# Attention steps moved ahead of the last two projection chunks, with the value tiles cleared in two parts

### Which function is being tuned?

```
for l in range(2):
    h = rmsnorm(x, norm_mix_g[l])
    qa, ka, va, qb, kb, vb, ga, gb = split(h @ w_in[l])
    qa, ka, qb, kb = per-head rmsnorm of each
    ya = dilated windows (128,1), (512,4), (2048,16) over 8 heads, softmaxes joined by their denominators
    yb = windowed attention of +-128 tokens, 8 query heads, 2 key heads, a sink per head
    x += (sigmoid(ga) * (ya @ W_A) + sigmoid(gb) * (yb @ W_B)) @ W_out
    x += SwiGLU(rmsnorm(x))
    x += sigmoid(rmsnorm(x) @ W_pg) * (p[l] @ W_pp)
```

### Which lines change?

The first pair's projections of chunks 2 and 3 are no longer done before the first step. They form a list (`opening`) that stands ahead of the other fill, and the pair's first four steps (query block 0 of both heads) each take 4.5 us of it; what is left is drained before the fifth step. In the first layer the norm of chunk 3 moves into that list too, in both layers its second half does. A step waits for the projections that it reads and no longer for all of the pair's. The border of the value tiles is cleared in two parts: the 17 tiles of the first pattern, and the other 36; in the second layer the first part is done earlier, behind a `down` product. For that the space of two later weights moves in the buffer G. In the first layer's start, the queue that loads x writes the tables to DRAM and reads the first one back between chunks 1 and 2 of x, and reads the other three after the first value tiles.

```diff
+                    own = three(2 * c + u, 0, k1, q1, v1, o1, lambda j: [f"vt1{(4 * Q + j) // 4}"], 0, g)
+                    for st in own:
+                        st["unit"] = 2 * min(Q + 1, 3) + 1
+                    steps += own
...
-        def clear_vt(gate, l):
-            put("clrvt", gate=gate)
-            clr_vt[l] = tick("clr", 6)
+        def clear_vt(gate, l, part):
+            put("clrvt", gate=gate, part=part)
+            clr_vt[l][part] = tick("clr", 4)
...
+            def first_units(n, l, banks, stat):
+                return [q_unit(l, ("A", l, 0), 0, 512, 0, n, banks, stat), k_unit(l, ("A", l, 0), 128, 512, 0, n, banks, stat),
+                        v_unit(l, ("A", l, 0), 0, 2 * n, banks), v_unit(l, ("A", l, 0), 0, 2 * n + 1, banks)]
+
             def upfront(n, l):
-                run_all(weave([q_unit(l, ("A", l, 0), 0, 512, 0, n, bank8, bank8), k_unit(l, ("A", l, 0), 128, 512, 0, n, bank8, bank8),
-                               v_unit(l, ("A", l, 0), 0, 2 * n, bank8), v_unit(l, ("A", l, 0), 0, 2 * n + 1, bank8)]))
+                run_all(weave(first_units(n, l, bank8, bank8)))
 
             if l == 0:
-                clear_vt(None, 0)
-                for n in range(NTC):
+                clear_vt(None, 0, 0)
+                clear_vt(None, 0, 1)
+                for n in range(3):
                     norm_a(n, False)
                     norm_b(0, 0, n, False)
-                    if n == 0:
-                        clear_x(0, 0)
-                    if n == 1:
-                        clear_x(1, 0)
+                    if n < 2:
+                        clear_x(n, 0)
                     if n >= 1:
                         upfront(n - 1, 0)
-                flips(2)
-                upfront(3, 0)
+                vt_loads(0, ("q", 0), None, clr_vt[0][0])
+                vt_loads(0, ("q", 1), None, clr_vt[0][0])
                 flips(0)
-                wissue(1, ("c_e0", 16))
-                wissue(2, ("c_e3", 16))
-                f3 = flips(3)
-                clear_kb([f3["dve"], ("c_f0", 16), ("c_f1", 16), ("c_f2", 16), ("c_f3", 16)], 0)
-            wdone(("A", l, 0))
+                put("tables")
...
-            wdone(("A", l, 0))
...
-            for part in [("q", q) for q in range(4)] + [("r", r) for r in range(4)]:
-                vt_loads(0, part, None, clr_vt[l])
...
+            up2 = first_units(2, l, dbank, sbank)
+            up3 = first_units(3, l, dbank, sbank)
+
+            def chunk3(l=l):
+                if l > 0:
+                    region_at[3] = xs_at[3]
+                norm_b(l, 0, 3, False, dbank)
+
+            def rest_of_tables():
+                flips(2)
+                flips(1)
+                f3 = flips(3)
+                wissue(1, ("xl31", 16))
+                wissue(2, ("c_e3", 16))
+                clear_kb([f3["dve"], ("c_f0", 16), ("c_f1", 16), ("c_f2", 16), ("c_f3", 16)], 0)
+
+            def vt_rest(l=l):
+                vt_loads(0, ("q", 3), None, clr_vt[l][0])
+                for r in range(4):
+                    vt_loads(0, ("r", r), None, clr_vt[l][1])
+            opening = weave(up2[:2])
+            if l == 0:
+                opening.append((0.0, lambda: norm_a(3, False)))
+            opening += weave(up2[2:]) + [(0.0, lambda l=l: vt_loads(0, ("q", 2), None, clr_vt[l][0])), (1.73, chunk3)] + weave(up3)
+            opening.append((0.0, vt_rest))
+            if l == 0:
+                opening.append((0.0, rest_of_tables))
+            opening.append((0.0, lambda l=l: wdone(("A", l, 0))))
...
-                    st["fill"] = (tot - 4.0) / 35.0 if c == 0 else tot / 37.0
+                    st["fill"] = tot / 35.0 if c == 0 else tot / 37.0
                     st["pair"] = (l, c)
                 if c == 0:
-                    ps_[1]["fill"] = ps_[2]["fill"] = 2.5
+                    for st in ps_[:4]:
+                        st["fill"] = OPEN_FILL
+
+                    def opened():
+                        while opening_left[0]:
+                            fill.q.popleft()[1]()
+                    ps_[4]["pre"] = opened
 
                 def pre(c=c):
                     fill.drain()
+                    if c == 0:
+                        opening_left[0] = 1
+                        fill.add(opening + [(0.0, lambda: opening_left.__setitem__(0, 0))])
                     fill.add(segs[c])
...
+            if not last_layer:
+                clear_vt(d1, l + 1, 0)
...
-            clear_vt(pp_gate[0], l + 1)
+            clear_vt(pp_gate[0], l + 1, 1)
             clear_kb([pp_gate[0]], l + 1)
-            upfront(2, l + 1)
-            norm_b(l + 1, 0, 3, False)
-            region_at[3] = xs_at[3]
-            upfront(3, l + 1)
+            vt_loads(0, ("q", 0), None, clr_vt[l + 1][0])
+            vt_loads(0, ("q", 1), None, clr_vt[l + 1][0])
...
-                        if new(pair_units[l_][c_][-1]["done"]):
-                            e.wait_ge(*at(pair_units[l_][c_][-1]["done"]))
+                        u = pair_units[l_][c_][st["unit"]]
+                        if new(u["done"]):
+                            e.wait_ge(*at(u["done"]))
...
+                    t0_, t1_ = ((0, 17), (17, 53))[it["part"]]
+                    zero = (((U0, 0, 1), (U1, 16, 17)), ((U0, 17, 21), (U1, 33, 37)))[it["part"]]
                     for f0 in (0, 192):
                         if after():
                             e.wait_ge(sem["clr"], done[0] - 1)
-                        e.memset(vt[:, :, f0:f0 + 64], 1.0).then_inc(sem["clr"], 1)
-                    for sl, t0, t1 in ((U0, 0, 1), (U1, 16, 17), (U0, 17, 21), (U1, 33, 37)):
+                        e.memset(vt[:, t0_:t1_, f0:f0 + 64], 1.0).then_inc(sem["clr"], 1)
+                    for sl, t0, t1 in zero:
...
+            x_in(0)
+            x_in(1)
+            for i in (0, 2, 1, 3):
+                table_out(i)
+            table_in(0)
+            x_in(2)
+            x_in(3)
             for it in plan:
                 kind = it["kind"]
-                if kind == "vfin":
+                if kind == "tables":
+                    table_in(2)
+                    table_in(1)
+                    e.wait_ge(sem["full3"], 1)
+                    table_in(3)
```

More of the change, by code:

```diff
@@ L176, in build @@
         hid = Gv(0, 45056, BF16).rearrange("p (n f t) -> p n f t", n=4, f=11)
-        ppT = Gv(0, 8192, BF16).rearrange("p (c t) -> p c t", c=2)
-        WPP = Gv(11264, 4096, BF16).rearrange("p (k n) -> p k n", k=2)
+        ppT = Gv(14336, 8192, BF16).rearrange("p (c t) -> p c t", c=2)
+        WPP = Gv(10240, 4096, BF16).rearrange("p (k n) -> p k n", k=2)
         Emat = Gv(27136, 8192, F32)
@@ L328, in norm_a, with norm_b @@
             squares[n] = put("nsq", n=n, pair=pair, x=x_at[n], h=h_gate[n], sq=[tick("nsq"), tick("nsq")], sum=tick("npair") if pair else None)
-        def norm_b(l, gcol, n, pair=True):
+        def norm_b(l, gcol, n, pair=True, banks=bank8):
             ri = rot("scr", range(4))
@@ L335, in norm_b @@
             put("norm", n=n, col=l * NVL + gcol, c0=4 if pair else 0, ready=src["sum"] if pair else src["sq"][1],
-                bank=take(bank8()), ri=ri, gate=scr_gate[ri], rs=tick("rs"), hn=h_at[n])
+                bank=take(banks()), ri=ri, gate=scr_gate[ri], rs=tick("rs"), hn=h_at[n])
             scr_gate[ri] = ("hn", h_at[n] + 8)
@@ L497, in build @@
         LOGS = 3
+        OPEN_FILL = 4.5
         MERGE_B = 12
@@ L571, in v1 @@
                         return vt[:, 4 * Q + j, vcol(u)]
-                    steps += three(2 * c + u, 0, k1, q1, v1, o1, lambda j: [f"vt1{(4 * Q + j) // 4}"], 0, g)
+                    own = three(2 * c + u, 0, k1, q1, v1, o1, lambda j: [f"vt1{(4 * Q + j) // 4}"], 0, g)
+                    for st in own:
+                        st["unit"] = 2 * min(Q + 1, 3) + 1
+                    steps += own
                     def post(g, u=u, Q=Q):
@@ L605, in v2 @@
                         return vt[:, 17 + 4 * j + r4, vcol(u)]
+                    steps[-1]["unit"] = 7
                     steps += three(h, 256, k2, q2, v2, o2, lambda j: [f"vt2{r4}"], 1, g)
+                    steps[-1]["unit"] = steps[-2]["unit"] = 7
                     def post(g, u=u, r4=r4, d=den):
@@ L867, in build @@
         clr_x = [[None, None] for _ in range(n_layers)]
-        clr_vt, clr_kb = [None] * n_layers, [None] * n_layers
+        clr_vt, clr_kb = [[None, None] for _ in range(n_layers)], [None] * n_layers
         def clear_x(n, l):
@@ L883, in flips @@
             it = put("flip", which=which)
-            it["act"] = tick("flipa", 1 if which == 2 else 2) if which in (0, 2) else None
+            it["act"] = tick("flipa", 3 - which) if which in (1, 2) else None
             it["dve"] = tick("flipv", 2 if which == 0 else 1) if which in (0, 3) else None
@@ L941, in build @@
             fill = Fill()
+            opening_left = [0]
             steps = []
@@ L945, in hook @@
                     if c < 3:
```

(27 more changed lines are left out.)

### What does the profiler show before the change?

The page is one execution under the profiler, slowest core; times in us unless marked ns, Lnnn a source line. Parts: engine busy times, 40 slices in busy tenths (PEclk is TensorE's granted clock), DMA queues, the critical chain, the costliest instruction groups (busy, mean ns, idle before and its releaser), DMA issues.

```text
span 2197.3 us, 33595 instructions; the slowest of 8 cores (2189.4 to 2197.3 us)
## 1 busy us (share of the span) xinstructions
PE 2070.3 (94%) x10912; PEld 1016.3 (46%) x10912; DVE 1160.8 (53%) x1963; ACT 938.9 (43%) x1523; POOL 179.7 (8%) x193
## 2 busy tenths in 40 slices
PE   5888889999999999999988887999999999999998
PEld 1565543444444444444446555444444444444443
DVE  3788888655511221125866888886544113211376
ACT  4688888433311001113656888874423110011232
POOL 4110000110010001000130100001100100010000
PEclk9999999999999999999999999999999999999999
DMA  8651314592663304431253413237653721162103
GB/s 229 109 71 30 59 20 59 120 149 39 97 83 38 39 1 59 62 39 29 82 126 73 56 33 50 39 59 142 117 85 41 101 39 20 13 88 30 31 28 134
DMA packets 226753, 149.23 MB, mean 68 GB/s; under 512 B 88667, under 2 KB 204539, under 8 KB 226555
## 3 DMA queue, kind: packets, MB, share of 16 engines
q0 software_dynamic: 143920, 85.01, 30.2%
q1 hardware_dynamic: 82668, 62.09, 9.5%
HBM read 211.07 MB, written 21.00 MB: 106 GB/s over the span
## 4 chain that ended last, share of the span: by engine, by line
PE 85%; ACT 6%; issue 4%; DVE 3%; DMA 2%; ACTq 0%; POOL 0%; DVEq 0%; SPq 0%; POOLq 0%
PE ps L1281 28%; PE ps L1186 15%; PE ps L1294 14%; PE ps L1267 5%; PE ps L1256 5%; PE ps L1306 4%; PE ps L1227 4%; PE ps L1245 4%; PE ps L1197 2%; ACT YP L1382 2%; DMA ring<-w_in 2%; PE ps L1176 1%; PE ps L1315 1%; PE ps L1207 1%; ACT scr L1372 1%
## 5 line engine op out<-in xcount | busy, mean ns | idle before, releaser
L1281 PE MATMUL ps<-hT,ring 128*128 128x512 bf16 x2816 | 608.8, 379 | 0.0
L1186 PE MATMUL ps<-hT,ring 128*128 128x512 bf16 x1856 | 487.4, 384 | 10.2 <-DMA ring<-w_in 6.6
L1281 PEld LDWEIGHTS ps<-hT,ring 128*128 128x128 bf16 x2816 | 275.6, 98 | 332.2
L1414 ACT ACTIVATE scr<-ps 128x512 f32<-128x512 f32 x176 | 95.5, 595 | 629.9 <-PE ps L1281 629.8
L1585 DVE TENSOR_TENSOR G<-ps,scr 128x512 bf16<-128x512 f32 x176 | 113.4, 686 | 465.6 <-PE ps L1281 465.6
L1382 ACT ACTIVATE YP<-ps 128x512 bf16<-128x512 f32 x504 | 290.1, 591 | 100.0 <-PE ps L1227 94.5
L1294 PE MATMUL ps<-G,YP 128*128 128x512 bf16 x1408 | 305.2, 379 | 0.0
L1186 PEld LDWEIGHTS ps<-hT,ring 128*128 128x128 bf16 x1856 | 181.7, 99 | 179.7 <-issue 22.4
L1498 DVE TENSOR_TENSOR YP<-YP,Ebuf 128x512 bf16<-128x512 bf16 x504 | 203.2, 419 | 38.5 <-ACT YP L1382 35.2
L1245 PE MATMUL ps<-YP,G 128*128 128x128 bf16 (+2 forms) x1080 | 195.5, 270 | 29.5 <-DVE YP L1498 11.6
L1294 PEld LDWEIGHTS ps<-G,YP 128*128 128x128 bf16 x1408 | 137.7, 98 | 166.2
(11 more groups left out here) (92 smaller groups left out, 1885.7 us busy)
## 6 DMA issues: line engine op xcount, KB each, us to landing
X<-x SPq DMA_DIRECT2D x16, 1024.0 KB, 14.1
ring<-w_in POOLq DMA_DIRECT2D x26, 512.0 KB, 9.0
YP<-w_ffn_down POOLq DMA_DIRECT2D x8, 1408.0 KB, 17.8
ring<-w_ffn_gate POOLq DMA_DIRECT2D x20, 512.0 KB, 8.3
ring<-w_ffn_up POOLq DMA_DIRECT2D x20, 512.0 KB, 10.3
ring<-w_in POOLq DMA_DIRECT2D x8, 1024.0 KB, 12.0
ring<-w_out POOLq DMA_DIRECT2D x8, 1024.0 KB, 11.9
xscr<-X SPq DMA_DIRECT2D x8, 1024.0 KB, 4.2
```

The lines of the kernel that those rows point to most:

```text
L1186: mm = e.matmul(psb[bank["b"]][:, :], lhsT=it["lhsT"], rhs=it["rhs"], start=(k == 0), stop=(k == 7))
L1281: mm = e.matmul(psb[bank["b"]][:, :], lhsT=it["W"][:, wi, k, it["mi"] * 128:(it["mi"] + 1) * 128], rhs=hc(k, n), start=(k == 0), stop=(k = ...
```

### How long did it take before?

| what | before |
|---|---|
| timed runs, lowest / median / highest | 2198.57 / 2433.84 / 2545.8 us |
| profiled execution, its own time | 2198.85 us |
| its span on the slowest core, and on the quickest | 2197.3 us, 2189.4 us |
| TensorE matmul busy | 2070.3 us (94%) |
| VectorE busy | 1160.8 us (53%) |
| ScalarE busy | 938.9 us (43%) |
| the chain that ended last | TensorE 85%, ScalarE 6%, issue 4%, VectorE 3%, DMA 2% |

### What did the forecast say?

It took TensorE, where the change acts, to be bound by other engines' latency, not its own work. Terms 4.9 + 5 + 6 - 2 gave about 14 us off 2198.6, so 2184 us, range 2168 to 2201.

### What happened to the run time?

New time over old: 0.9949, so faster.

The kernel with the change takes 2188.09 us (median of 7 runs, lowest 2186.95), against 2200.5 us for the kernel before on the same chip (median of 7, lowest 2198.23). The ratio is 0.9949, with a 95% interval of 0.9938 to 0.9960, about 11 us less.

The account below looks back on a forecast made before the run.

Parts of the forecast that it names:

- 2 us given back: Steady attention: the four steps' exps and factors contend with the norms on already tight queues, so 2 us are lost again.
- The value tiles' 4.9 us: Passage between the layers: TensorE's 4.9 us wait for value tiles goes, as they travel behind about 13 us of fill.
- About 5 of the other 11 us: Passage between the layers: four steps beside projections save about 5 us of TensorE's waits for q/k squares and normalised chunk.
- About 6 us: Start of the first layer: about 6 us of TensorE idle at chunks 2 and 3 is taken off.
- The way to the other side: First layer: chunks 2 and 3 of x queue behind the table's DRAM trip; 15 us lost, time about 2204 us.

### Why the prediction came out at the right time, and where its reasons were wrong

**The main cause.** The prediction was 2184 us, in a range of 2168 to 2201, and within 2%; the kernel took 2188.09 us. Its reason, that attention steps woven among the projections fill TensorE's waits, was not what gave the time. Two side effects on transfers gave it. First, the first value tiles are now read back behind the values of chunks 0 and 1 alone, where they had waited for the stores of all four chunks. With that alone, and no step moved, the passage from the first layer's SwiGLU to the second's fell from 1080.6 to 1075.4 us (median of the cores), the whole change's being 1075.1, and the kernel took 2192.7 us instead of about 2200. Second, in the first layer chunks 2 and 3 of x now come behind a table's trip through DRAM, and the first weights, on another queue, land earlier: their longest transfer took 23.6 to 24.9 us instead of 32.3 to 33.9. With both transfer effects and no step moved, the first layer's SwiGLU began at 567.4 us, against 574.4 before and 570.8 with the whole change. With the early value tiles and chunks 2 and 3 of x simply held until the first weights had landed, again with no step moved, the kernel took 2184.4 us, 0.9951 (0.9934 to 0.9968) of the time before; with the whole change but all of x asked for first, it took 2195.2 us.

That the sum came so near is partly luck. It had 14 us, and 11 were measured: about 5 us at the passage and 2 us given back, which both did not come, stand with opposite signs, the first layer was put too high, and the value tiles gave more than their wait on the slowest core.

**The value tiles' 4.9 us: right.** The prediction took the whole wait off, and it vanished, and with it the half-clock stretch behind it, where the granted clock was 0.50 on seven of the eight cores. On core 1, the slowest, the passage fell with the early value tiles alone from 1083.6 to 1075.7 us, by more than the 4.9 us of the wait. The Trainium skill, page "TensorE: Matmul & The Clock Gate", part 1, says that the engine's recent activity gates its clock; the trace agrees, with the clock falling behind the wait on these seven cores. Wrong was the credit: the prediction let the tiles "travel behind about 13 us of fill", when it was enough to ask for them earlier. The chain of waits of the kernel before could have told it (core 1; start us, us, what):

```profile
1161.82 1.30 DVE X L1481 x2
1163.18 7.40 DMA vscr<-X
...
1171.82 2.72 DMA G<-vscr
```

The store ahead of that load is the one behind the last projections, that of chunk 3, which the first steps do not read.

**"About 5 of the other 11 us" at the passage: this step failed.** The prediction let the four steps fill part of TensorE's waits for the q and k squares and for the normalised chunk. These waits were 8.0 and 3.3 us, and are 9.2 and 2.5. With the weaving on top of the earlier value tiles the passage is 0.3 us shorter, 1075.1 against 1075.4, no more. Why is argued from the plan: the first steps bring hardly any matmuls of their own, TensorE works off the plan in order, and when a projection in it waits for ScalarE, a score behind it waits too; the norm of chunk 3 stands in the list ahead of chunk 3's projections and of all other fill, so little is left to cover it. What the traces show is a new cost: the longest single wait for the squares grew from 1.8 to 2.9 us, and behind it the granted clock fell to 0.50, on core 0 from 1136 to 1142 us. All eight cores have this stretch when the second layer's steps are woven, and none has it when they are not.

**"About 6 us" in the first layer: too high, and wrong in cause.** The start gave 3.6 us. It was put down to idle time at chunks 2 and 3; but the stretch from 60 to 80 us, where chunk 3 stands, became emptier, 13.56 us busy against 16.71. The first score came 28 us earlier (84 to 56 us, median of the cores) and the first value product only 4 us (91.2 to 87.2). What was won is the start of the projections, at 31.7 us instead of 37.8 on the slowest cores. The prediction left the landing of the first weights where it was; TensorE had waited 6.6 us for them, and that wait is gone. Weaving cost part of that back. ScalarE works off its plan in order as well, and the squares of chunk 3's norm now stand behind the first steps and behind the q and k of chunk 2: they began at 63.9 us (median of the cores), against 59.7 before and 53.4 with the same transfers but no step moved. Woven with x loaded first, the projections began at 38.3 us again, and the first layer's SwiGLU at 578.6 us, later than before the change.

Chain of waits of the kernel after, core 0 (start us, us, what):

```profile
8.17 17.85 DMA fscr<-G
26.08 0.35 SPq L1739
26.48 0.43 SPq L1729
26.96 14.35 DMA X<-x
41.39 1.92 ACT hT L1387
...
64.39 3.70 ACT hT L1387 x2
68.09 0.46 issue
68.56 1.69 PE ps L1215 x7
```

**The way to the other side, chunk 2 of x late behind the table: in the chain, but no loss.** The prediction feared 15 us lost there. The table's trip (17.85 us) and the load (14.35 us) do end last ahead of the second half of chunk 2's squares. Yet these squares began at 39.4 us against 46.3 before, because ScalarE had stood up to 8.7 us behind the first projections, and these now came earlier. The prediction saw the delay to x and overlooked what the delay frees: the Trainium skill, page "DMA: Bandwidth & Descriptors", section "Issuing engines are not separate DMA queues", says that transfers started by different engines run on the same 16 DMA engines and interleave. The traces agree: with all of x asked for first, the first weights were 34.04 us under way and TensorE waited 6.6 us for them; with half of it held back, the projections began at 31.7 us straight behind the norm's sums.

**2 us given back in the steady attention: not seen.** From the first value product to the last of the pairs the median core took 338.5 us before and 339.2 after in the first layer, 339.5 and 339.0 in the second.

**What stays open.** Without the weaving but with the change's own transfers, two cores waited about 5 us for the first layer's value tiles, and the time of the slowest core, 2189.3 us, was not better than the whole change's. So weaving does buy something that the medians do not show: starts between 569.3 and 572.2 us on all cores, where without it they ran from 564.9 to 574.4. That the other three tables, asked for right behind the first value tiles, delay these on some cores is likely, but no run isolated it: with x held by the weights and the tables late, no core waited for value tiles in the first 200 us. Open too is why core 0 before kept its clock behind a wait of 2.8 us while three cores with the same wait lost theirs.

### What carries over to other kernels?

When a change reorders work, list what it does to each transfer: which stores a load waits for, and which loads share the DMA engines with the one that ends last. Test this part first, alone, with the compute engines' order untouched; here the transfers alone, with x held for the first weights, gave as much as the whole change, and the large reordering was about 3 us of loss on the median core in one profile each, in exchange for more even cores. A step put early fills nothing if it stands, in an engine's order, behind the very waits it is to cover.

### What was not expected of the hardware?

Behind one and the same wait for the value tiles, 2.8 us, the granted clock fell to 0.50 on cores 2, 3 and 6 of the kernel before and stayed at 1.00 on core 0. The passage took 1079.5, 1080.2 and 1079.5 us on those three and 1078.7 on core 0, so the half clock goes with 0.8 to 1.5 us more, though the passages may differ elsewhere too. And holding 4 MB of x back let the first projections begin at 30.4 to 32.0 us on the eight cores after the change, against 36.5 to 38.2 before, and did not delay the norm of the first chunk that was held: with x held for the weights its squares began at 37.3 to 39.6 us, against 45.4 to 48.0 before.
